# Who modulates the latent columns of two junctions: GpSimd or ScalarE

## The edit

ScalarE modulates every segment of a chunk, one instruction for each; GpSimd's `modulate_side` and its semaphores go, and the waits count all segments on one semaphore. In J3, with one segment a half, the same instructions remain. Lines of the changed kernel are 12 lower from here on.

```diff
     def normal(self, eng, i, k):
 
-        eng.wait_ge(self.modulated[i], k + 1)
-        if len(self.segments[i]) > 1:
-            eng.wait_ge(self.side[i], k + 1)
+        eng.wait_ge(self.modulated[i], len(self.segments[i]) * (k + 1))
...
     def modulate(self, act, i, k):
-        a, w, s = self.segments[i][0]
         act.wait_ge(self.gain_ready, 1)
         act.wait_ge(self.normed[i], k + 1)
-        self.core.nc.scalar.activation(self.dst[:, k, a:a + w], self.dst[:, k, a:a + w], ACT.Identity,
-                                       bias=self.core.mod[:, self.shift + k, s:s + 1],
-                                       scale=self.core.gain[:, self.slot, k, s:s + 1]).then_inc(self.modulated[i], 1)
+        for a, w, s in self.segments[i]:
+            self.core.nc.scalar.activation(self.dst[:, k, a:a + w], self.dst[:, k, a:a + w], ACT.Identity,
+                                           bias=self.core.mod[:, self.shift + k, s:s + 1],
+                                           scale=self.core.gain[:, self.slot, k, s:s + 1]) \
+                .then_inc(self.modulated[i], 1)
...
-    def modulate_side(self, pool):
-        for i in range(2):
-            for a, w, s in self.segments[i][1:]:
-                pool.wait_ge(self.gain_ready, 1)
-                for k in range(KD):
-                    pool.wait_ge(self.normed[i], k + 1)
-                    self.core.nc.gpsimd.tensor_scalar(
-                        self.dst[:, k, a:a + w], self.dst[:, k, a:a + w], self.core.gain[:, self.slot, k, s:s + 1],
-                        self.core.mod[:, self.shift + k, s:s + 1], ALU.mult, ALU.add).then_inc(self.side[i], 1)
...
                 jn.gate_gains(pool)
-                jn.modulate_side(pool)
             if ahead is not None:
                 weight_quarters(pool, ahead, stream.arrived(pool, len(units)), sums_ready, 0)
...
             jn.gate_gains(pool)
-            jn.modulate_side(pool)
             for i in range(2, units):
                 w = stream.arrived(pool, i + min(max(i - 1, 0), len(mods)))
```

More of the change, by code:

```diff
@@ L875, in __init__ @@
                 "y_squares", "y_sum", "y_ln", "y_rstd", "gate_gain_ready", "gain_ready", "x_sum", "x_ln", "x_rstd")]
-        self.scaled, self.x_added, self.x_sq, self.normed, self.modulated, self.side = [
+        self.scaled, self.x_added, self.x_sq, self.normed, self.modulated = [
             [ph.sem(f"{x}{i}") for i in range(2)] for x in (
-                "y_scaled", "x_added", "x_squares", "normed", "modulated", "modulated_side")]
+                "y_scaled", "x_added", "x_squares", "normed", "modulated")]
     def half(self, t, i):
```

## What the kernel has to compute

```python
def _modulate(x, g, shift, scale):
    return _rms_norm(x, g) * (1 + scale) + shift
...
        x = x + gx1 * _rms_norm(_token_mixer(h, kv_ctx, rope, lp, lam, lam_init), g_post_mix[l])
        hm = _modulate(x, g_pre_mlp[l], sx2, cx2)
        x = x + gx2 * _rms_norm(_sq_relu_mlp(hm, w_ff1[l], w_ff2[l]), g_post_mlp[l])
...
            xc = xc + gc1 * _rms_norm(_token_mixer(hc, kv_ctx, None, lp, lam, lam_init), g_post_mix[l])
            hcm = _modulate(xc, g_pre_mlp[l], sc2, cc2)
```

## Where the time went without the edit

| | us |
|---|---|
| median of 3 runs | 4049.62 |
| lowest, highest | 4049.5, 4056.49 |
| the profiled execution | 4058.97 |
| its span in the profile | 4057.0 |

### Its profile

How to read it: one execution, slowest core, us unless ns; L and a number is a source line. 1 busy time by engine, 2 the same in 40 slices (tenths; PEclk the granted TensorE clock), 3 DMA queues, 4 the chain that set the end, 5 groups by cost and what they waited for, 6 DMA issues and landing times. The chain is left out here.

```text
span 4057.0 us, 47768 instructions
## 1 busy us (share of the span) xinstructions
PE 3804.3 (94%) x18222; PEld 2593.7 (64%) x18222; DVE 1880.4 (46%) x3494; ACT 833.6 (21%) x1685; POOL 1011.8 (25%) x876
## 2 busy tenths in 40 slices
PE   8978969999989989999999999999999999989998
PEld 6766735555465557555555555555887777768887
DVE  4354332222322266788554566655225655243445
ACT  2133221111111155211213000001213511220001
POOL 1301200000003310223333232232152034443443
PEclk9987979999999999999999999999999999999999
DMA  5410179999811100122221232221110022212221
GB/s 219 184 48 16 63 292 391 393 395 393 345 40 52 47 12 1 62 83 96 78 101 42 96 123 104 104 104 52 47 63 32 4 70 74 92 63 84 84 92 55
DMA packets 72446, 476.18 MB, mean 117 GB/s; under 512 B 8288, under 2 KB 9696, under 8 KB 18976
## 3 DMA queue, kind: packets, MB, share of 16 engines
q1 hardware_dynamic: 69008, 462.40, 30.5%
q0 software_dynamic: 2640, 8.65, 0.7%
q10 hardware_dynamic: 576, 2.10, 0.1%
HBM read 468.92 MB, written 4.19 MB: 117 GB/s over the span
## 5 line engine op out<-in xcount | busy, mean ns | idle before, releaser
L1027 PE MATMUL ps<-projected,weight_ring 128*128 128x384 f32 (+1 forms) x672 | 245.8, 521 | 0.0
L3531 PE MATMUL ps<-projected,weight_ring 128*128 128x384 f32 (+1 forms) x768 | 223.0, 434 | 1.2 <-DVE mlp_u L3730 0.7
L2431 DVE SCALAR_TENSOR_TENSOR sb_x_all<-ps,sb_modulation_ada,sb_x_all 128x512 f32<-128x512 f32 x144 | 106.5, 750 | 245.1 <-PE ps L2267 215.6
L1027 PEld LDWEIGHTS ps<-projected,weight_ring 128*128 128x128 f32 x672 | 127.7, 190 | 106.1 <-issue 45.9
L3531 PEld LDWEIGHTS ps<-projected,weight_ring 128*128 128x128 f32 x768 | 144.8, 190 | 62.5 <-issue 3.0
L1413 DVE TENSOR_REDUCE attention_shift<-ps 128x1 f32<-128x768 f32 (+1 forms) x160 | 131.0, 846 | 75.7 <-PE ps L1301 75.2
L3531 PE MATMUL ps<-projected,mlp_weight_sums 128*128 128x384 f32 x480 | 166.0, 489 | 0.0
L3531 PE MATMUL ps<-h2b,weight_ring 128*128 128x384 f32 (+1 forms) x512 | 153.3, 444 | 5.9 <-ACT h2b L940 5.9
L2954 DVE SCALAR_TENSOR_TENSOR projected<-projected,sb_vectors 128x497 f32<-128x497 f32 (+26 forms) x270 | 157.9, 650 | 1.6
L1301 PE MATMUL ps<-projected 64*128 64x256 f32 (+1 forms) x576 | 134.9, 523 | 24.9 <-DVE projected L1442 15.0
L2814 PE MATMUL ps<-projected,gate_sums 128*128 128x384 f32 (+1 forms) x512 | 151.1, 439 | 5.0 <-POOL gate_sums L3094 5.0
(11 more groups left out here) (668 smaller groups left out, 7757.1 us busy)
## 6 DMA issues: line engine op xcount, KB each, us to landing
weight_ring<-w_stream SPq DMA_DIRECT2D x217, 1024.0 KB, 5.0
expert_weights<-w_moe SPq DMA_DIRECT2D x125, 1024.0 KB, 23.2
weight_ring<-w_moe SPq DMA_DIRECT2D x40, 1024.0 KB, 24.6
h2b<-w_moe SPq DMA_DIRECT2D x33, 1024.0 KB, 23.7
weight_ring<-w_stream SPq DMA_DIRECT2D x16, 512.0 KB, 3.7
weight_ring<-w_stream SPq DMA_DIRECT2D x16, 384.0 KB, 3.3
sb_x_all<-xT SPq DMA_DIRECT2D x4, 768.0 KB, 6.8
tokens<-h_tokens ACTq DMA_DIRECT2D x4, 512.0 KB, 9.4
```

The lines of the kernel that those rows point to most:

```text
L1027: ins = nc.tensor.matmul(core.ps[:, 2 * slot + half, 0:n], w_of(k), h_of(k)[:, a:a + n], start=(first and k == 0), stop=(last and k == chu ...
L2431: v.scalar_tensor_tensor(core.x[:, k, NCTX:T], ps[:, bank, :], core.mods["ada"][:, 40 + k, 1:2], core.x[:, k, NCTX:T], ALU.mult, ALU.add). ...
L3531: ins = nc.tensor.matmul(acc, wq[:, k, :], bq[:, k, :], start=(first and k == 0), stop=(last and k == 3), skip_group_check=True)
```

## Forecast, written ahead of the run

PE, busy 94% of the span, bounds the kernel, so only its queue's lateness at junctions counts. J1 4.45 plus J2 6.4 made +10.9 us on the median 4049.62: 4060.5, with 8 in 10 between 4054 and 4067.

## Measured

The kernel needs nearly the same time, 0.32% more.

The changed kernel takes 4064.3 us in the median of 8 runs (4056.8 to 4072.2), the kernel before 4050.4 of 8 beside it. The ratio is 1.0032, 95% interval 1.0023 to 1.0041, so +13 us, between +9.3 and +16.6. Forecast were +10.9: the same sign, and a size inside the interval.

A forecast was written before the change was run, and what follows sets the result against it.

The forecast's parts named there:

- The weight sums come forward, at 1.04 each: J1 and J2, half 0: four earlier GpSimd weight sums hold up gapless VectorE work, 4.15 us a junction.
- the clears: J2, GpSimd ahead of the gate gain: two semaphores fewer to clear, at 0.07 each, -0.14 us.
- Both bounds: Weight sums' cost a junction: nothing if GpSimd is kept out, 5.4 us if VectorE loses the whole of each.
- ScalarE in J1, 0.3: J1: with eight more ScalarE instructions the first chunk is ready later, so PE starts 0.3 us late.
- ScalarE in J2, 2.4: J2, PE's first job: eight more ScalarE instructions make PE read chunk 7 later, +2.4 us (bounds +1.6 and +3.3).
- What is taken from half 1 gives nothing: Half 1's two adds lose 2.1 us of stretch ahead of VectorE waits of 6.2 and 14.4 us: no gain.
- The clock, taken as 0: PE's first products after J1 and J2: granted clock change taken as 0, bound 1.7 us a junction either way.
- J1 +4.45, J2 +6.4: Junction totals: J1 4.15 + 0.3, J2 4.15 + 2.4 - 0.14, together +10.9 us.
- Kept out: Rival, half 0: GpSimd gets in only when the norms begin; 2.6 us left, 4052.2; chance 0.12.
- GpSimd freed: Rival: sums kept out in half 0 and the end hangs on half 1's freed adds; 4048.0; chance 0.04.
- Slow clock longer: Rival, after both junctions: forecast plus at most 3.4 us from PE's products at half speed; 4064; chance 0.10.

The follow-up runs named there:

- j3_late: Kernel before, with GpSimd's J3 weight sums held longer, the first unit's until half 1's adds are done, the second's for its later need: ratio 0.9984 (0.9975 to 0.9994).
- early_sums: Kernel before, with only GpSimd's queue order changed in J1 and J2, side instructions behind the first unit's weight sums: ratio 1.0025 (1.0016 to 1.0034).
- the second execution: The changed kernel profiled once more with nothing edited: 4056.2 us, beside one execution of the kernel before with 4055.6.
- j3_held: Kernel before, with GpSimd's weight sums of J3 alone held until the eighth norm of half 0: ratio 0.9992 (0.9983 to 1.0001).

## Afterwards

### Why the prediction was right, point by point

- *The weight sums come forward, at 1.04 each* (4.15 a junction). The first norm is 4.12 later in J1 and 4.07 in J2, after 0.14 fewer for the clears; and with the same sums early and nothing else changed, 4.10 and 4.11. Held back, it is 0. Both bounds are excluded: VectorE is not spared (0), and does not lose the sums' whole length (5.4). The price carried over from J3 although the VectorE instructions there have 256 columns and those of J1 384: it hangs on the sums. The Trainium skill (SBUF — State Buffer, "SBUF: two separate sides") has each engine waiting for a whole instruction of the other; here 1.04 of 1.35, and 0.37 of 0.75 with one input, so with the profile's full length put in for a whole instruction the loss would be overrated by 30% for the sums, and by a factor of two for the instructions with one input.
- *ScalarE in J1, 0.3.* PE's first product is 4.37 later, the first norm 4.12: 0.25. Without the sums the phase of J1 is 637.82, and 637.52 in `j3_late`, with J1 as before and the half-speed stretches at the same places: 0.3.
- *ScalarE in J2, 2.4.* A piece is 480 ns long, as worked out; chunk 7 is read 30.17 us behind the beginning instead of 23.71, +6.46, of which 4.07 are the sums: 2.4. The estimate by the Trainium skill (Perfetto Trace Analysis, the note below the table of an instruction's stages), 0.25 a piece and 1.4 in all, falls by both numbers; the page's factor is for a copy, and these instructions have a scale and a bias from SBUF besides.
- *What is taken from half 1 gives nothing.* Right: VectorE waits there 7.2 and 20.0 us now, and in `early_sums` the freed adds gave nothing back. The rows are of the changed kernel's waits (wait, total, times, longest):

```profile
DVE h2b L984 <- ACT ps L925: 7.2, 1, 7.2
DVE h2b L984 <- ACT ps L925: 20.0, 1, 20.0
```

- *The clock, taken as 0.* This is the term that was off, if inside its bound of 1.7 a junction. In J1 PE ran at half speed for 5.9 us behind its first product before, and for 2.9 in the changed kernel, and of 4.37 us at the first product the phase keeps 2.77: 1.6 back. In the second execution no half speed was left behind PE's start, and 2.4 are kept at the 200th product. J1 of the kernel before is itself 637.5 or 638.9 long, by 3.4 or 6.8 us of half speed, so how much comes back depends on which of its executions one compares with. In J2 the paced job brought a stretch of its own at +1.1. The two go against one another: that the profiled sum, 10.3, lies so near the forecast is in part luck, for it holds two clock terms that cancel and that the forecast does not have.
- *J1 +4.45, J2 +6.4.* Measured in the profiled execution +2.8 and +7.5, together 10.3 for 10.9. The other execution gives +2.4 (0.5 in the phase's length, without the far stretch) and +6.5, 8.9. Against J1 and J2 of `j3_held` and `j3_late` the profiled one gives 12.1. The timed runs say +13 (9.3 to 16.6), and what is left up to 13 is inside the interval.
- *The rivals.* "Kept out" fell with the first norm. "GpSimd freed" fell too: its place, VectorE's wait behind half 1, is longer than before. "Slow clock longer" named 4064, and 4064.3 was measured, but not by its mechanism: it is half true in J2 (+1.1), and in J1 the slow clock behind PE's start is shorter than before.

### What to carry to other kernels

Taking work off an engine also moves up what stands behind it in its queue. Before such an edit, read that queue's next instructions, work out when their inputs are there, and what another engine does at that time; if it is a gapless stretch of VectorE on the path, make them wait until that engine reads PSUM or waits itself. Such a hold may pay where nobody looked (J3: the first norm 6.9 us earlier for two lines), but only when it reaches past every stretch on the path: released one half too early, it kept 2.3 of 6.9.

The kernel before with J3's longer hold beats the kernel before by 0.16% (0.06 to 0.25). A kernel that has it together with the change's other parts was not run.

### What the runs showed of the hardware that I had not expected

- GpSimd with one input of SBUF and constants holds VectorE up too: 0.37 us for an instruction of 0.75 (128x512), against 1.04 for a sum of two inputs.
- With scalars from columns of SBUF, GpSimd's instruction that meets gapless VectorE work is stretched (1.95 us for the first, others 1.0 to 1.3, instead of 0.75), and VectorE loses as much as without (1.58 and 1.48). A sum of two inputs can be stretched too: 2.58 us in one execution, 1.58 at the same place in another.
- Around the end of a job in which PE waits 0.44 to 0.59 us for each of its last chunks, 3.4 us at half the granted clock came in four of five profiles; with four idle products in its waits, or no squares between ScalarE's pieces, none came in one profile each. It cost 1.1 us where it could be read by itself.
- PE's waits of about 1.95 us in the phase of J1, three in each execution, were followed by a stretch of 3.4 us at half speed once in nine of eleven profiles and never in two. Each such stretch cost 1.7 us.
